# New orders in the FFN, its last steps and cross-attention of a decoder layer on 8 cores

## The edit

- FFN: the first up block of a step comes ahead of the first two down blocks, and the VectorE list follows.
- Last three steps: six down blocks stand in one group behind the sum of the norm. Each of the five last tiles has a buffer of its own for the norm's factor, and GpSimd multiplies the tiles 10, 11, 12 and half of 13 by gain and factor, in two operations. The last sum follows its squares one by one.
- Attention: the output blocks of the fifth tile stand between the first scores. The scaling of the probabilities moves from GpSimd to VectorE, the squares of norms 3 and 4 from ScalarE to GpSimd, some of VectorE's products (norms 6 and 7) to a later place.
- The query weights load in two halves with a semaphore each, the first one convolution block earlier.
- LRU stage: the scaling of the input weights and the memory's products stand earlier in VectorE's step.

The diff, cut to its core:

```diff
         var = TMPF[:, 2870:3280]
         cvs = TMPF[:, 3280:4920].rearrange("p (j n) -> p j n", j=4)
         rsn = XTB[1].bitcast(F32)[:, 1640:2050]
+        rsf = [XTB[1].bitcast(F32)[:, 410 * i:410 * i + 410] for i in range(5)]
         h2T = [WIN[:, :, 1024 + 410 * i:1434 + 410 * i] for i in range(2)]
         WQ = WIN[:, :, 0:1024]
...
                 dve_zx(h, n, 1)
                 dve_scan(h, t - 1, 2)
                 dve_scan(h, t - 1, 3)
+                if t == 2:
+                    h.wait_ge(d_mem, 16)
+                    h.tensor_tensor(out=xsqm[:, :, :], in0=mT0[:, :, :], in1=mT0[:, :, :], op=ALU.mult).then_inc(s_xsm, 1)
+                if t == 4:
+                    h.wait_ge(s_rsm, 1)
+                    for k in range(8):
+                        h.scalar_tensor_tensor(out=mT[:, k, :], in0=mT0[:, k, :], scalar=P("gm", k), in1=rsm[:, :],
+                                               op0=ALU.mult, op1=ALU.mult).then_inc(s_mT, 1)
+                if 7 <= t <= 10:
+                    h.wait_ge(d_win1, 64)
+                    for k in (2 * t - 14, 2 * t - 13):
+                        h.tensor_scalar(out=WIN[:, k, 512:2048], in0=WIN[:, k, 512:2048], scalar1=P("g1", k), scalar2=None,
+                                        op0=ALU.mult).then_inc(s_wgD, 1)
                 nx = t + 2 if t < 2 else t + 3
                 dve_zx(h, n, 2)
                 if n < OWN0:
                     dve_gc(h, n, 3)
...
-                if 7 <= t <= 10:
-                    h.wait_ge(d_win1, 64)
-                    for k in (2 * t - 14, 2 * t - 13):
-                        h.tensor_scalar(out=WIN[:, k, 512:2048], in0=WIN[:, k, 512:2048], scalar1=P("g1", k), scalar2=None,
-                                        op0=ALU.mult).then_inc(s_wgD, 1)
             for j in range(4):
...
             return h2T[u % 2][:, m, :] if n < 5 else h3T[u][:, m, 2:2 + TU] if n < 10 else xsqf[:, m, :]
+        RSN = lambda n: rsn if n < 10 else rsf[n - 10]
+
         def act_sq(h, n, ms=range(8)):
...
                 h.activation(out=nrm_dst(n, m), in_=nrm_src(n, m), func=AF.Square).then_inc(s_sqn, 1)
+        SQN = lambda n: 8 * n + 8 if n < 3 else 8 * n - 8
+
+        def pool_sq(h, n):
+            for m in range(8):
+                h.wait_ge(s_xadd, 8 * n + m + 1)
+                if m == 0:
+                    h.wait_ge(s_q, 8 * (n - 1))
+                h.tensor_tensor(out=nrm_dst(n, m), in0=nrm_src(n, m), in1=nrm_src(n, m), op=ALU.mult).then_inc(s_sqnP, 1)
+
         def pe_ssn(h, n, bank):
-            h.wait_ge(s_sqn, 8 * n + 8)
+            if n in (3, 4):
+                h.wait_ge(s_sqnP, 8 * (n - 2))
+            else:
+                h.wait_ge(s_sqn, SQN(n))
             mm(h, PS[bank][:, 0:TU], [(ones1[:], nrm_dst(n, m)) for m in range(8)]).then_inc(s_ssn, 1)
         def act_rsn(h, n, bank):
+            r = RSN(n)
             h.wait_ge(s_ssn, n + 1)
-            if n > 0:
+            if 0 < n < 10:
                 h.wait_ge(s_hn, 8 * n)
-            h.activation(out=rsn, in_=PS[bank][:, 0:TU], func=AF.Ln, scale=1.0 / D, bias=epsc[:, 0:1]).then_inc(s_lnn, 1)
+            h.activation(out=r, in_=PS[bank][:, 0:TU], func=AF.Ln, scale=1.0 / D, bias=epsc[:, 0:1]).then_inc(s_lnn, 1)
             h.wait_ge(s_lnn, n + 1)
-            h.activation(out=rsn, in_=rsn, func=AF.Exp, scale=-0.5).then_inc(s_rsn, 1)
+            h.activation(out=r, in_=r, func=AF.Exp, scale=-0.5).then_inc(s_rsn, 1)
...
             for m in ms:
                 out = nrm_src(n, m) if n >= 10 else nrm_dst(n, m)
-                h.scalar_tensor_tensor(out=out, in0=nrm_src(n, m), scalar=P(g, m), in1=rsn, op0=ALU.mult,
+                h.scalar_tensor_tensor(out=out, in0=nrm_src(n, m), scalar=P(g, m), in1=RSN(n), op0=ALU.mult,
                                        op1=ALU.mult).then_inc(s_hn, 1)
             if n == 5 and ms[-1] == 7:
                 h.wait_ge(s_hn, 8 * n + 8)
...
                 if u == 0:
                     if m == 0:
                         h.wait_ge(d_wq, 32)
+                    if m == 4:
+                        h.wait_ge(d_wqb, 32)
                     if m < 4:
...
         def pe_att(h):
             pe_S(h, 0, (0, 1))
-            pe_q(h, 1, range(4))
+            pe_outp(h, 4, range(4))
             pe_S(h, 0, (2, 3))
-            pe_q(h, 1, range(4, 8))
+            pe_outp(h, 4, range(4, 8))
+            pe_q(h, 1, range(8))
             for u in range(5):
...
             act_exp(h, 0, 0)
             act_exp(h, 0, 1)
-            evac_q(h, 1, (1, 3))
+            act_sq(h, 2, range(4))
             act_exp(h, 0, 2)
             act_exp(h, 0, 3)
-            evac_q(h, 1, (5, 7))
-            act_sq(h, 2)
+            act_sq(h, 2, range(4, 8))
+            evac_q(h, 1, (1, 3, 5, 7))
             for u in range(5):
                 for hh in range(4):
                     act_oT(h, u, hh)
                 act_rsn(h, (2, 4, 6, 7, 8)[u], 7)
-                if u == 0:
-                    act_sq(h, 3)
                 if u < 4:
...
                 if u < 3:
                     evac_q(h, u + 2, (1, 3, 5, 7))
-                if u == 0:
-                    act_sq(h, 4)
                 act_sq(h, 5 + u)
...
         def dve_att(h):
             evac_q(h, 0, (0, 2, 4, 6))
-            dve_xadd(h, 4)
             dve_max(h, 0, 0)
             dve_max(h, 0, 1)
-            evac_q(h, 1, (0, 2))
+            dve_xadd(h, 4, range(4))
             dve_rd(h, 0, 0)
             dve_max(h, 0, 2)
             dve_rd(h, 0, 1)
             dve_max(h, 0, 3)
-            evac_q(h, 1, (4, 6))
+            dve_xadd(h, 4, range(4, 8))
+            dve_pn(h, 0, 0)
+            dve_pn(h, 0, 1)
             dve_rd(h, 0, 2)
             dve_rd(h, 0, 3)
+            dve_pn(h, 0, 2)
+            dve_pn(h, 0, 3)
+            evac_q(h, 1, (0, 2, 4, 6))
             for u in range(5):
                 n = (2, 4, 6, 7, 8)[u]
+                late = u in (2, 3)
                 for hh in range(4):
                     dve_pT(h, u, hh)
+                    if u in (3, 4):
+                        dve_hn(h, n - 1, (2 * hh, 2 * hh + 1))
                 if u < 4:
...
                 for m in range(8):
                     dve_ax(h, u, (m,))
-                    dve_hn(h, n, (m,))
+                    if not late:
+                        dve_hn(h, n, (m,))
                     if u < 4 and m == 3:
...
                         dve_rd(h, u + 1, 1)
                         dve_max(h, u + 1, 3)
+                    if u < 4 and m in (5, 6):
+                        dve_pn(h, u + 1, m - 5)
                 if u < 4:
                     dve_rd(h, u + 1, 2)
                     dve_rd(h, u + 1, 3)
+                    dve_pn(h, u + 1, 2)
+                    dve_pn(h, u + 1, 3)
                 for m in range(4):
...
                         dve_hn(h, (3, 5)[u], (2 * m, 2 * m + 1))
-        def pool_att(h, u):
-            for b in range(4):
-                cnt, B = BCNT[b], 4 * u + b
-                h.wait_ge(s_rd, B + 1)
-                for hh in range(4):
-                    h.tensor_scalar(out=pb[0:cnt, b, hh, :], in0=pb[0:cnt, b, hh, :],
-                                    scalar1=rden[0:cnt, 4 * b + hh:4 * b + hh + 1], scalar2=None,
-                                    op0=ALU.mult).then_inc(s_pn, 1)
+        def dve_pn(h, u, b):
+            cnt, B = BCNT[b], 4 * u + b
+            h.wait_ge(s_rd, B + 1)
+            for hh in range(4):
+                h.tensor_scalar(out=pb[0:cnt, b, hh, :], in0=pb[0:cnt, b, hh, :],
+                                scalar1=rden[0:cnt, 4 * b + hh:4 * b + hh + 1], scalar2=None,
+                                op0=ALU.mult).then_inc(s_pn, 1)
...
                 SEQ_DN.append(("n", s - 17))
             SEQ_DN += [("d", 8 * s - 8 + m) for m in range(2, 8)]
-        SEQ_DN += [("d", 232), ("d", 233), ("n", 13)] + [("d", 234 + m) for m in range(6)] + [("n", 14)]
+        SEQ_DN += [("n", 13)] + [("d", 232 + m) for m in range(8)] + [("n", 14)]
         DPOS = {it: i for i, it in enumerate(SEQ_DN)}
         DB = {it: 5 + i % 3 for i, it in enumerate(SEQ_DN)}
...
             for s in range(30):
                 pe_fgate(h, s, 0)
                 pe_fgate(h, s, 1)
+                pe_up(h, s, 0)
                 if s > 0:
                     pe_down(h, s - 1, (0, 1))
                 if s >= 27:
                     pe_fsum(h, s - 17)
-                pe_up(h, s, 0)
+                    pe_down(h, s - 1, range(2, 8))
                 pe_fgate(h, s, 2)
-                if s > 0:
+                if 0 < s < 27:
                     pe_down(h, s - 1, (2, 3))
                 pe_up(h, s, 1)
                 pe_fgate(h, s, 3)
-                if s > 0:
+                if 0 < s < 27:
                     pe_down(h, s - 1, (4, 5))
                 pe_up(h, s, 2)
-                if s > 0:
+                if 0 < s < 27:
                     pe_down(h, s - 1, (6, 7))
                 pe_up(h, s, 3)
```

(93 more changed lines are left out.)

## The computation

```python
y = jnp.concatenate([y_lru, c], axis=-1) @ w_out[l]      # RG-LRU heads and conv heads
x = x + y
h = rms_norm(x, xa_norm_g[l]); m = rms_norm(mem, mem_norm_g[l])
q = (h @ w_q[l]).reshape(bsz, s, XA_HEADS, XA_HD)         # 4 heads of 256, 256 memory tokens
scores = jnp.einsum("bshd,bmhd->bhsm", q, k) * (XA_HD ** -0.5)
p = jax.nn.softmax(scores, axis=-1)
x = x + jnp.einsum("bhsm,bmhd->bshd", p, v).reshape(bsz, s, d) @ w_o[l]
h = rms_norm(x, ffn_norm_g[l])
g, u = jnp.split(h @ w_up[l], 2, axis=-1)
g = causal_dwconv(g, ffn_conv_w[l], ffn_conv_b[l])        # 3 taps
x = x + (jax.nn.gelu(g, approximate=True) * u) @ w_down[l]
return rms_norm(x, final_norm_g)
```

## Where the time went without the edit

| What | before |
|---|---|
| median of three runs | 1447.51 us |
| profiled execution, its own time | 1445.49 us |
| span of the profile (the slowest core; all cores 1429.4 to 1444.0) | 1444.0 us |
| busy over the span: TensorE, VectorE, ScalarE, GpSimd | 1257.8, 874.0, 658.8, 267.8 us |
| 690 to 850 us (attention): TensorE, VectorE, ScalarE, GpSimd | 137.4, 91.4, 85.3, 68.7 us of 160 |
| 850 to 1380 us (FFN): the same | 492.7, 326.1, 156.7, 17.8 us of 530 |
| 1380 to 1444 us (the end): the same | 41.3, 40.0, 24.4, 0.0 us of 64 |

### Profiler output for the unedited kernel

One profiled execution on the slowest core, in us unless ns is written; L12 is line 12 of the kernel. 1 busy time (PEld: TensorE's weight loads), 2 busy tenths in 40 slices (PEclk: granted clock), 3 DMA queues, 4 the chain that ended last, 5 costly groups with the idle time before them and its releaser, 6 DMA issues.

```text
span 1444.0 us, 21720 instructions; the slowest of 8 cores (1429.4 to 1444.0 us)
## 1 busy us (share of the span) xinstructions
PE 1257.8 (87%) x6760; PEld 653.2 (45%) x6760; DVE 874.0 (61%) x1496; ACT 658.8 (46%) x1103; POOL 267.8 (19%) x343
## 2 busy tenths in 40 slices
PE   3778798879999989989889978999999999999875
PEld 1223343334444545545555544555555555555432
DVE  4686887776665423433557556666666666666566
ACT  1768796746557524423555543222222222223453
POOL 3223343321146200002424530010010100100000
PEclk9999899989999999999999999999999999999988
DMA  9737472301100570051000541032050310500024
GB/s 122 108 59 117 70 113 45 38 11 25 25 1 1 93 199 1 1 98 20 1 1 1 88 67 22 1 49 41 1 88 1 58 31 1 88 1 1 18 77 140
DMA packets 54446, 69.45 MB, mean 48 GB/s; under 512 B 1856, under 2 KB 44992, under 8 KB 54336
## 3 DMA queue, kind: packets, MB, share of 16 engines
q0 software_dynamic: 43552, 51.12, 23.6%
q1 hardware_dynamic: 10784, 16.95, 4.0%
HBM read 110.80 MB, written 8.39 MB: 83 GB/s over the span
## 4 chain that ended last, share of the span: by engine, by line
PE 68%; DVE 11%; issue 8%; ACT 6%; DMA 5%; POOL 1%; DVEq 1%; ACTq 0%; POOLq 0%
PE ps L180 65%; DMA WS<-w_out 2%; DVE mx L1088 2%; DMA WS<-w_in 1%; DVE RX L785 1%; PE ps L286 1%; ACT KVR L1260 1%; DVE WS L1295 1%; DMA WS<-w_q 1%; DVE RX L506 1%; DVE RX L491 1%; PE ps L290 1%; DVE XTB L535 1%; ACT WS L449 1%; DVE TMP L549 1%
## 5 line engine op out<-in xcount | busy, mean ns | idle before, releaser
L180 PE MATMUL ps<-WS,XTB 128*128 128x410 bf16 x1270 | 247.8, 342 | 51.0 <-DVE WS L1295 32.1
L180 PE MATMUL ps<-WS 128*128 128x410 bf16 (+1 forms) x1398 | 258.2, 340 | 9.3 <-DMA WS<-w_q 4.8
L1255 ACT ACTIVATE KVR<-ps,pvs 128x410 f32<-128x410 f32 x120 | 83.0, 692 | 312.5 <-PE ps L180 312.5
L180 PE MATMUL ps<-XTB,WS 128*128 128x416 bf16 (+2 forms) x1024 | 220.7, 369 | 1.6 <-DVE WS L1437 1.6
L180 PEld LDWEIGHTS ps<-WS,XTB 128*128 128x128 bf16 x1270 | 122.6, 98 | 160.5 <-issue 70.2
L180 PEld LDWEIGHTS ps<-WS 128*128 128x128 bf16 x1398 | 136.8, 98 | 120.8 <-issue 16.4
L180 PE MATMUL ps<-MIXR,WS 128*128 128x410 bf16 (+2 forms) x992 | 186.4, 334 | 5.4 <-DMA WS<-w_out 5.4
L180 PE MATMUL ps<-TMP,WS 128*128 128x410 bf16 (+1 forms) x864 | 167.5, 340 | 4.0 <-DVE RX L1107 4.0
L180 PEld LDWEIGHTS ps<-XTB,WS 128*128 128x128 bf16 x1024 | 101.4, 102 | 108.6 <-issue 28.3
L1295 DVE TENSOR_TENSOR WS<-KVR,ps 128x410 bf16<-128x410 f32 x120 | 68.9, 574 | 112.9 <-ACT KVR L1260 110.0
L180 PEld LDWEIGHTS ps<-MIXR,WS 128*128 128x128 bf16 x992 | 96.3, 97 | 80.9 <-issue 8.2
(11 more groups left out here) (153 smaller groups left out, 1409.8 us busy)
## 6 DMA issues: line engine op xcount, KB each, us to landing
WS<-w_up POOLq DMA_DIRECT2D x24, 512.0 KB, 8.5
XTB<-xT POOLq DMA_DIRECT2D x22, 512.0 KB, 9.8
RX<-xT SPq DMA_DIRECT2D x5, 1640.0 KB, 29.3
y<-RX SPq DMA_DIRECT2D x16, 410.0 KB, 3.1
XTB<-w_down POOLq DMA_DIRECT2D x6, 1024.0 KB, 15.9
XTB<-xT POOLq DMA_DIRECT2D x10, 416.0 KB, 7.6
WS<-w_kv POOLq DMA_DIRECT2D x4, 1024.0 KB, 10.6
WS<-w_in POOLq DMA_DIRECT2D x4, 512.0 KB, 13.6
```

The costliest lines, as they stand in the source:

```text
L180: ins = h.matmul(out, l, r, start=(i == 0), stop=(i == len(pairs) - 1))
L1255: h.activation(out=acc[k % 4], in_=PS[k % 3][:, 2:2 + TU], func=AF.Identity, scale=P("fcw", 48 + hc), bias=P("fcb", hc)).then_inc(s_aff, 1)
```

## Measured

Faster: a run takes 3.2% less time than it did.

The changed kernel takes 1400.72 us (median of four runs, 1400.39 to 1402.31), beside 1446.96 us for the kernel before in the same comparison. The ratio is 0.9678, with a 95% interval of 0.9653 to 0.9703: 46 us less. In a few executions of these kernels four of the eight cores run slower at a lower granted clock; ratios, differences and means of the cores leave those executions out, while a median given beside an experiment's ratio can include one of them and then lies up to 2 us high.

What follows compares the result with a forecast made beforehand. TensorE was taken to bound the kernel, busy 492.7 of 530 us in the FFN, with GpSimd the new limit at the end; 30 + 20 + 8 + 4 + 2 = 64 us off 1447.5 gave about 1383 us, range 1367 to 1403.

Steps and rivals of the forecast that it cites:

- 30 us in the FFN steps: FFN steps: an up block (1.4 us) ahead of the down blocks covers a wait of about 1.1 us a step; about 30 us.
- 20 in the last steps: Last FFN steps: products of four tiles go to GpSimd and down blocks are grouped; 20 us won.
- 8 in attention: Attention: probability scaling taken from GpSimd to VectorE and first softmax filled with output blocks; about 8 us.
- 4 at the query weights: Query weights' load: the 4.8 us wait mostly goes by the earlier half load; 4 us.
- 2 in the LRU stage: LRU stage: the moved weight scaling gives 2 us.
- GpSimd would be the new limit: Kernel's end: 28 GpSimd blocks of 2.5 us, 70 us in all, end near 1424 us of before's clock.
- the 3 us for the store behind GpSimd's last product: Kernel's end: 3 us for the store, included in GpSimd's end near 1424 us.
- The forecast's way to a slower kernel: Last steps: down blocks starve on three PSUM banks, GpSimd products take 5 us a block; near 1453 us; chance of slower 0.02.

## Afterwards

### Why the prediction was right, and where its sizes were off

The kernel was forecast at 1383 us, from 1447.5, as the sum of five gains: 30 us in the FFN steps, 20 in the last steps, 8 in attention, 4 at the query weights and 2 in the LRU stage. It took 1400.7 us (ratio 0.9678, 0.9653 to 0.9703), inside the stated 1367 to 1403 us, but 2 us from its upper edge; 46 us were gained, not 64. Four of the five gains were forecast too large or with the wrong sign, and attention, forecast too small, gave a little back.

The main cause of the outcome is the order of the FFN step. Before, the first two down blocks of a step stood right behind its second gate block and waited about 1 us in every step for the last hidden block of the step before, whose gelu ScalarE issues only after the next step's first gate block. An up block ahead of them covers that. With this order alone the kernel took 1422.2 us (ratio 0.9818, 0.9803 to 0.9832), 26 us less, and TensorE ran without a pause up to the last three steps (16.87 us a step in the changed kernel, in place of 17.90). The mechanism was forecast; 30 us was 4 too many, because the 32.1 us of idle time that the profile put down to this wait also hold 4.3 us from the last three steps on, which have another form. Steps times the difference, 26 x 1.03 = 27 us, would have been the better sum.

The last steps, whose final products go to GpSimd, were forecast at 20 us and gave 13: with all changes to the FFN and its last steps, and nothing else, the kernel took 1408.7 us (ratio 0.9727, 0.9687 to 0.9767) against the 1422.2 us; on the mean of the cores it was 14 us. That GpSimd would be the new limit was right, even in its length: 69.4 us for its 28 blocks where 70 were forecast. With its scaling left out, half of its operations, the kernel took 1387.9 us (ratio 0.957, 0.955 to 0.9589), and GpSimd waited 11.5 and 6.9 us for its factors; in part because VectorE's products beside it then took 0.57 us each in place of 0.92. The step that failed is the 3 us for the store behind GpSimd's last product. It was 11.7 us on the slowest core and about 14 on the mean of the cores, since the stores are issued in one fixed order, and those of VectorE's finished blocks stand behind GpSimd's: seven stores of 0.42 MB start at 1387 us and move at 264 GB/s. In the kernel before, 3.6 us passed from the last product (of VectorE there) to the end at 1444.0 us:

```profile
1435.87 4.54 DVE L785 SCALAR_TENSOR_TENSOR RX<-RX,pvs,XTB 128x410 f32<-128x410 f32 x8 [5.17 <-ACT XTB L777]
```

With the stores of VectorE's blocks issued ahead of GpSimd's last two, and nothing else changed, the kernel took 1393.8 us (ratio 0.9628, 0.9609 to 0.9646), 7 us less than the changed kernel's 1400.7.

The LRU stage was forecast at 2 us less and came out 3 us longer. The scaling of the weights seemed a neutral piece of work to be put in VectorE's slack. Each scaling did get faster (0.60 us on the mean in place of 1.32; 0.56 and 1.5 us in the step looked at), but the squares behind it slid onto GpSimd's four products, where one takes about 5 us in place of 0.6. With the scaling and the memory's products back in their old place the kernel took 1396.7 us (ratio 0.9645, 0.9629 to 0.9661), 5 us less than the changed kernel, and its convolution started 2 us earlier; over seven traces of kernels with the one and the other place it is 3 us. The trace of before had the warning: in that kernel it was the scaling, beside the same GpSimd products, that took over twice its time. The Trainium skill, SBUF — State Buffer, section "Who interferes with whom", says that a VectorE instruction with two SBUF inputs contends with a GpSimd instruction that reads SBUF, over a port pair that they share, and that the one which issues second is blocked. The trace agrees that the second one is blocked: a square that started 0.26 us behind the first of GpSimd's products took 5.22 us. It waited through four GpSimd instructions in a row, not through one.

Attention was forecast at 8 us and gave 10.8 on the mean of the cores: TensorE's wait for GpSimd's probability scaling, 10.7 us on one core, became 2.3 us with the scaling on VectorE, which takes 0.28 us for what took GpSimd 0.97. Some of it is clock: in the main part of attention the granted clock was 0.95 before and 0.99 after, and the same matmuls took 143.9 us in place of 146.6. This part was seen in the traces only; no run splits it from the output blocks that fill the first softmax. The load of the query weights in two halves, the first one earlier, was forecast at 4 us, the wait on one core. The wait did go, on all eight cores, but the stretch in which it stood, from the start of the convolution to the first query block, hardly changed: 158.2 to 157.8 us on the mean of the cores, 163.5 to 163.7 on the slowest. TensorE now waits 3 us in the same place for the first query blocks to be copied out of PSUM, and what sets the slowest core apart there is its wait for the output weights, 5.4 us before and 4.8 after, which the forecast did not name. How much of attention's gain belongs to the load was not tested.

The forecast's way to a slower kernel, down blocks starved of PSUM banks and GpSimd blocks of 5 us, didn't occur: TensorE's waits in the last steps added up to 3.5 us, and a GpSimd block took 2.5 us.

### What to carry to other kernels

A wait that comes back in every step of a long loop is worth more than it looks, and one independent block moved ahead of it can cover it; count it as steps times the length by which a step exceeds its matmuls, not by the idle total of a group. When work goes to a slower engine at the end of a kernel, follow it through the stores: bytes that become ready together at the end cost their transfer at full rate, so finished tiles should be stored first and nothing should queue behind the slow engine. Before moving an instruction of VectorE, look at what it pushes onto GpSimd's stretch, for an instruction with two operands in SBUF may wait there for the whole stretch, as one of 0.65 us did for 5 us here.

### What the runs showed of the hardware that was not expected

- A VectorE product of two SBUF tiles (128x1024 or 128x960, bf16), 0.65 us otherwise, took about 5 us when it started beside four GpSimd products in a row. A VectorE scaling of one SBUF tile (128x1536) took 1.5 us in place of 0.56 away from them, and GpSimd's four products beside it 6.00 us in place of 4.94. These two took turns: the two scalings ended at 236.9 and 238.4 us, each 0.4 us behind the end of one GpSimd product (236.5 and 238.0 us), and the GpSimd product behind each took 1.57 us in place of 1.23. The square, with two operands in SBUF, got no such turn. Why the one is let in between and the other isn't was not tested.
- Products of two SBUF tiles in f32 (128x410) beside GpSimd's alternating operations took 0.92 us each in place of 0.57, and GpSimd's scaling 1.64 us in place of 1.32.
- TensorE busy without a pause for 440 us kept a granted clock of 1.00, full speed (2.4 GHz). In the kernel before, with a pause of about 1 us in every step, it was 1.00 too, from 890 to 1340 us: neither the pauses nor their absence cost clock.
- The last stores moved at 263 to 265 GB/s on the changed kernel's slowest core, and at 165 to 174 GB/s with the DMA engines as full (share 1.09) in the run with the other store order; on another core of that run it was 225 to 300 GB/s, at shares of 0.77 to 1.06. Why the rate differs between cores was not tested.
